# The inverse in the scan, as 32x32 blocks on four parts of the array

## What was changed

Levels 1 to 4 stay within blocks of BK = 32, so only the four diagonal 32x32 blocks (two of each direction) are kept, one on each strip of 32 partitions, 32 columns wide. `up` and `grow` become four matmuls of 32x32 per head on the strips instead of two of 64x64; VectorE's and ScalarE's operations on them become 128x256 instead of 128x512. The transposition after level 4 writes into `inv`, strip by strip. The last level computes the one off-diagonal 32x32 block of each direction, and ScalarE takes one of the two results. The column sums (`end`) are computed in strips of 32 columns, and `update(1)` and `advance(1)` move ahead of `gram(1)` and `take_g(1)`. TOP is 5, FROM are the strips that hold the first factor and TO the strips that the product is written to.

```diff
@@ tiles and constants
-    while n < C:
+    while n < BK:
...
-        Ym, T, TT = (sb(n, [P, PAIR, CH, C]) for n in ("Ym", "T", "TT"))
-        TT1, Ym1 = sb("TT1", [P, PAIR, CH, C]), sb("Ym1", [P, PAIR, CH, C])
+        Ym, T, TT = (sb(n, [P, PAIR, CH, BK]) for n in ("Ym", "T", "TT"))
+        TT1, Ym1 = sb("TT1", [P, PAIR, CH, BK]), sb("Ym1", [P, PAIR, CH, BK])
...
+        strip4 = [slice(BK * s, BK * s + BK) for s in range(P // BK)]
+        own = [slice(BK * (s % 2), BK * (s % 2) + BK) for s in range(P // BK)]
+        narrow = lambda b: ps[:, b, 0:CH * BK].rearrange("p (h c) -> p h c", c=BK)
+        FROM, TO = (0, 3), (1, 2)
@@ ScalarE
-                        act.activation(T[:, j], bank(2 + j), ACT.Copy).then_inc(t_done, 1)
+                        act.activation(T[:, j], narrow(2 + j), ACT.Copy).then_inc(t_done, 1)
+
+                    def take_top(j):
+                        act.wait_ge(t_ps, i * (TOP * PAIR) + (at_step(TOP, j) + 1))
+                        act.activation(inv[par][strip4[3], j, :, 0:BK], narrow(2 + j)[strip4[3]], ACT.Copy
+                                       ).then_inc(top1_done, 1)
...
+                    for j in range(PAIR if ahead else 0):
+                        take_top(j)
@@ VectorE
+                for b in range(2):
+                    dve.memset(inv[b][:], 0.0)
...
-                            dve.copy_predicated(TT1[half[z], j],
-                                                turned0[half[z]].bitcast(I32).unsqueeze(1).broadcast_to([C, CH, C]),
-                                                grams[half[z], :, C:P]).then_inc(g_done, 1)
+                            for s in (2 * z, 2 * z + 1):
+                                keep = turned0[strip4[s]].bitcast(I32).unsqueeze(1).broadcast_to([BK, CH, BK])
+                                taken = dve.copy_predicated(TT1[strip4[s], j], keep,
+                                                            grams[strip4[s], :, C + BK * (s % 2):C + BK * (s % 2) + BK])
+                            taken.then_inc(g_done, 1)
...
-                        dve.tensor_tensor(Ym[:, j], bank(j),
-                                          levels[:, l, :].unsqueeze(1).broadcast_to([P, CH, C]), ALU.mult
-                                          ).then_inc(ym_done, 1)
+                        elif l < TOP:
+                            dve.tensor_tensor(Ym[:, j], narrow(j),
+                                              levels[:, l, :].unsqueeze(1).broadcast_to([P, CH, BK]), ALU.mult
+                                              ).then_inc(ym_done, 1)
+                        else:
+                            dve.tensor_copy(Ym[:, j], narrow(j)).then_inc(ym_done, 1)
...
-                        dve.transpose(TT[:, j], T[:, j]).then_inc(tt_done, 1)
+                        if l < TOP - 1:
+                            dve.transpose(TT[:, j], T[:, j]).then_inc(tt_done, 1)
+                            return
+                        for s, rows_of in enumerate(strip4):
+                            turned = dve.transpose(inv[par][rows_of, j, :, own[s]], T[rows_of, j])
+                        turned.then_inc(tt_done, 1)
...
-                        dve.tensor_tensor(inv[par][:, j], bank(2 + j), TT[:, j], ALU.add).then_inc(top_done, 1)
+                        dve.tensor_copy(inv[par][strip4[0], j, :, BK:C], narrow(2 + j)[strip4[0]]).then_inc(top_done, 1)
...
+                    if behind:
+                        advance(1)
+                    if ahead:
                         take_g(1)
                         first_level(1)
-                    if behind and not ahead:
-                        advance(1)
...
-                        if l == 2 and behind:
-                            advance(1)
@@ TensorE
-                                for z in range(NZ):
-                                    mm = pe.matmul(ps[half[1 - z], bX, j * CH + h:j * CH + h + 1],
-                                                   lw[half[z], j, h * HD:(h + 1) * HD], ones[half[z], :],
-                                                   start=True, stop=True)
+                                for s in range(4):
+                                    z, at = 1 - s // 2, h * HD + BK * (s % 2)
+                                    mm = pe.matmul(ps[strip4[s], bX, j * CH + h:j * CH + h + 1],
+                                                   lw[half[z], j, at:at + BK], ones[half[z], :], start=True, stop=True)
...
-                            for z in range(NZ):
-                                mm = pe.matmul(bank(j)[half[z], h, :], G[par][half[z], j, z, h, C:P],
-                                               T[half[z], j, h, :], start=True, stop=True)
+                            for s in range(4) if l < TOP else FROM:
+                                to = s if l < TOP else TO[s // 2]
+                                cols = slice(C + BK * (to % 2), C + BK * (to % 2) + BK)
+                                mm = pe.matmul(narrow(j)[strip4[to], h, :], G[par][strip4[s], j, s // 2, h, cols],
+                                               T[strip4[s], j, h, :], start=True, stop=True)
...
-                            for z in range(NZ):
-                                o = bank(2 + j)[half[z], h, :]
+                            for s, rows_of in enumerate(strip4) if l < TOP else ():
+                                o = narrow(2 + j)[rows_of, h, :]
...
-                                    mm = pe.matmul(o, TT[half[z], j, h, :], Ym[half[z], j, h, :], start=False,
-                                                   stop=True, skip_group_check=True)
-                                else:
-                                    mm = pe.matmul(o, Ym[half[z], j, h, :], TT[half[z], j, h, :], start=True,
-                                                   stop=True)
+                                    mm = pe.matmul(o, TT[rows_of, j, h, :], Ym[rows_of, j, h, :], start=False,
+                                                   stop=True, skip_group_check=True)
+                            for s, to in zip(TO, FROM) if l == TOP else ():
+                                mm = pe.matmul(narrow(2 + j)[strip4[to], h, :], Ym[strip4[s], j, h, :],
+                                               inv[par][strip4[s], j, h, own[s]], start=True, stop=True)
...
+                    if behind:
+                        update(1)
+                    if ahead:
                         gram(1)
                     if behind:
-                        update(1)
                         read_out(1)
```

More of the change, by code:

```diff
@@ L154, in scan_constants @@
     levels = []
+    by_block = lambda m: np.concatenate([m[b:b + BK, b:b + BK] for b in range(0, C, BK)], 0)
     n = 1
-    while n < C:
+    while n < BK:
         up = (i[:, None] // (2 * n) == i[None, :] // (2 * n)) & (i[:, None] // n != i[None, :] // n)
-        levels.append(np.concatenate([(up & before[1 - z]).astype(np.float32) for z in range(NZ)], 0))
+        levels.append(np.concatenate([by_block((up & before[1 - z]).astype(np.float32)) for z in range(NZ)], 0))
         n *= 2
@@ L164 @@
 LEVELS = 6
+BK = 32
 TABLES = {"ident": [P, P], "before": [P, P], "before_e": [NE, NE], "rev": [P, NG + NE], "br": [P, DEPTH, NG + NE],
@@ L1380, in scan_phase @@
         mask = sb("mask", [P, NZ, P])
-        levels = sb("levels", [P, LEVELS, C])
-        eye2 = sb("eye2", [P, C])
+        levels = sb("levels", [P, TOP, BK])
+        eye2 = sb("eye2", [P, BK])
         ones = sb("ones", [P, 1])
@@ L1392, in scan_phase @@
         G = [sb(f"G{b}", [P, PAIR, NZ, CH, P]) for b in range(2)]
-        Ym, T, TT = (sb(n, [P, PAIR, CH, C]) for n in ("Ym", "T", "TT"))
-        TT1, Ym1 = sb("TT1", [P, PAIR, CH, C]), sb("Ym1", [P, PAIR, CH, C])
-        turned0 = sb("turned0", [P, C])
+        Ym, T, TT = (sb(n, [P, PAIR, CH, BK]) for n in ("Ym", "T", "TT"))
+        TT1, Ym1 = sb("TT1", [P, PAIR, CH, BK]), sb("Ym1", [P, PAIR, CH, BK])
+        turned0 = sb("turned0", [P, BK])
         inv = [sb(f"inv{b}", [P, PAIR, CH, C]) for b in range(2)]
@@ L1410, in scan_phase @@
             sem(n) for n in ("turned", "rac_done", "kbc_done", "g_ps", "g_done"))
-        y_ps, ym_done, t_ps, t_done, tt_done, top_done, t1_done = (
-            sem(n) for n in ("y_ps", "ym_done", "t_ps", "t_done", "tt_done", "top_done", "t1_done"))
+        y_ps, ym_done, t_ps, t_done, tt_done, top_done, top1_done, t1_done = (
+            sem(n) for n in ("y_ps", "ym_done", "t_ps", "t_done", "tt_done", "top_done", "top1_done", "t1_done"))
         x_ps, x_done, u_ps, u_done, out_ps, out_done, s_ps, s_done = (
@@ L1441, in _ @@
                 sp.dma_start(levels[:].rearrange("p l n -> p (l n)"), ins["k_levels"]).then_inc(c_in, 16)
+                for s in strip4:
+                    sp.dma_start(eye2[s], ins["k_ident"][0:BK, 0:BK]).then_inc(c_in, 16)
                 for z in range(NZ):
-                    sp.dma_start(eye2[half[z]], ins["k_ident"][0:C, 0:C]).then_inc(c_in, 16)
```

(39 more changed lines are left out.)

## The program it belongs to

```python
def step(S, inp):
    r_t, w_t, k_t, v_t, a_t, b_t = inp
    sa = jnp.einsum('bhvk,bhk->bhv', S, a_t)
    S = S * w_t[:, :, None, :] + sa[..., None] * b_t[:, :, None, :] + v_t[..., None] * k_t[:, :, None, :]
    y = jnp.einsum('bhvk,bhk->bhv', S, r_t) if emit else None
    return S, y
```

## The kernel as it stood

| | |
|---|---|
| time, median of 3 runs | 4762.15 us (4761.56 to 4767.82) |
| the profiled execution's own time | 4760.44 us |
| its span in the profile | 4758.6 us |
| PE busy | 4037.3 us (85%), 38,594 records |
| PEld busy | 2387.5 us (50%) |
| DVE busy | 2174.2 us (46%) |
| ACT busy | 1195.0 us (25%) |
| scan stage of the first layer, from its first to its last matmul of a level | 1052.8 us to within 1340 us |
| PE busy between 1052 and 1340 us | 259.81 us of 288.00, mean granted clock 0.96 |
| PE busy between 3350 and 3880 us (holds the second layer's scan) | 466.16 us of 530.00, mean granted clock 0.94 |

### Profiler output for the unedited kernel

One profiled execution on the slowest core, in us unless ns is written; L12 is line 12 of the kernel. 1 busy time (PEld: TensorE's weight loads), 2 busy tenths in 40 slices (PEclk: granted clock), 3 DMA queues, 4 the chain that ended last, 5 costly groups with the idle time before them and its releaser, 6 DMA issues. The chain is left out here.

```text
span 4758.6 us, 90001 instructions
## 1 busy us (share of the span) xinstructions
PE 4037.3 (85%) x38594; PEld 2387.5 (50%) x38594; DVE 2174.2 (46%) x2888; ACT 1195.0 (25%) x1971; POOL 509.4 (11%) x522
## 2 busy tenths in 40 slices
PE   4997979979999795999959979799689979588892
PEld 1443536658888353444324445466578865333340
DVE  1566337756666543111116754477466655310014
ACT  0221127732322110000012211377223222000001
POOL 0232310001000100000003423100000000000001
PEclk7999969989999897999979989899799989699996
DMA  8466440023232755998977764400322223688995
GB/s 337 145 193 204 135 112 22 25 89 117 92 119 71 283 232 227 401 404 354 395 312 210 225 199 139 103 26 18 125 60 65 86 94 126 258 369 364 403 427 227
DMA packets 250854, 927.52 MB, mean 195 GB/s; under 512 B 36916, under 2 KB 100340, under 8 KB 221824
## 3 DMA queue, kind: packets, MB, share of 16 engines
q1 hardware_dynamic: 204312, 751.07, 42.4%
q0 software_dynamic: 28704, 117.20, 8.6%
q10 hardware_dynamic: 17480, 53.95, 2.9%
HBM read 717.07 MB, written 165.77 MB: 186 GB/s over the span
## 5 line engine op out<-in xcount | busy, mean ns | idle before, releaser
L855 PE MATMUL ps<-w,hT 128*128 128x480 f32 (+3 forms) x2240 | 874.7, 550 | 1.4 <-ACT hT L641 1.4
L2693 PE MATMUL ps<-w,xT 128*32 128x512 f32 (+2 forms) x3104 | 674.2, 618 | 69.6 <-DMA w<-in_e_w 64.6
L855 PEld LDWEIGHTS ps<-w,hT 128*128 128x128 f32 x2240 | 430.9, 196 | 424.4 <-issue 401.4
L2636 DVE TENSOR_TENSOR sg<-sg,ps 128x512 f32<-128x512 f32 x46 | 31.6, 688 | 981.6 <-ACT sg L2424 981.6
L2693 PEld LDWEIGHTS ps<-w,xT 128*32 128x32 f32 (+2 forms) x3104 | 239.9, 138 | 465.2 <-issue 452.4
L1167 DVE TENSOR_REDUCE nm<-ps 128x1 f32<-128x1280 f32 (+1 forms) x216 | 295.9, 1370 | 136.3 <-PE ps L1258 136.3
L2693 PE MATMUL ps<-w,hT 128*32 128x512 f32 (+2 forms) x1552 | 324.9, 594 | 3.5 <-ACT hT L2415 3.5
L1258 PE MATMUL ps<-KT,qs 32*128 32x512 f32 (+3 forms) x1200 | 281.4, 586 | 49.8 <-DMA ident<-in_k_ident 23.5
L1125 ACT ACTIVATE work<-ps,nm 128x1280 f32<-128x1280 f32 (+1 forms) x216 | 265.8, 1231 | 96.6 <-DVE nm L1167 92.4
L2169 PE MATMUL ps<-w_out,yT 128*128 128x512 f32 x576 | 257.1, 605 | 14.8 <-ACT yT L2009 14.8
L619 ACT ACTIVATE po<-ps 128x480 f32<-128x480 f32 (+3 forms) x140 | 75.0, 538 | 623.1 <-PE ps L855 617.3
(11 more groups left out here) (332 smaller groups left out, 5322.9 us busy)
## 6 DMA issues: line engine op xcount, KB each, us to landing
w<-in_e_w SPq DMA_DIRECT2D x192, 2048.0 KB, 20.2
wt<-in_w_mod SPq DMA_DIRECT2D x8, 3072.0 KB, 24.8
w_mod<-in_w_mod POOLq DMA_DIRECT2D x3, 8192.0 KB, 30.3
s_ye<-yo ACTq DMA_DIRECT2D x46, 512.0 KB, 10.7
w<-in_w_in SPq DMA_DIRECT2D x12, 1920.0 KB, 16.1
ra<-s_scan SPq DMA_DIRECT2D x160, 128.0 KB, 2.8
kb<-s_scan SPq DMA_DIRECT2D x160, 128.0 KB, 2.9
s_ye<-zero POOLq DMA_DIRECT2D x68, 256.0 KB, 3.4
```

The lines of the kernel that those rows point to most:

```text
L855: mm = pe.matmul(ps[:, c, a - c0:b - c0], hT[i % 2][:, t, :], w[:, c, t, a - c0:b - c0], start=(t == 0), stop=(t == DT - 1))
L2693: mm = pe.matmul(ps[lo:hi, bank, :], xs[:, t, lo:hi], w[p % 3][:, t, cols], start=(t == 0), stop=(t == nt - 1), skip_group_check=len(tiles ...
```

## On the chip

Slower: a run takes 6.2% more time than it did.

| | before | after |
|---|---|---|
| time, median | 4763.47 us | 5058.34 us (5054.21 to 5064.72) |
| ratio to before | | 1.0619, interval 1.0600 to 1.0637 |
| PE records | 38,594 | 50,114 |
| mean granted clock over the span | 0.915 | 0.85 |
| one step of the scan (mean of the first layer, of the second) | 51.5, 51.6 us | 65.6, 66.3 us |

The kernel became 295 us slower. Twenty steps, each 14.4 us longer, make 288 of them. 11.6 us of the 14.4 lie in the levels of the inverse, 2.8 in the rest of the step. (In the trace of the kernel before, the first layer's scan runs from 1053 to 1544 us and the second's from 3386 to 3876 us; the stretch that ends at 1340 us, given above for the first layer, is only a part of it.)

What follows compares the result with a forecast made beforehand. TensorE was taken as the limit in the inverse's levels. Gains of 1.0 us in each of four levels and 1.3 us from the moved update gave 5.3 us a step, 106 us in all: about 4655 us, range 4575 to 4765.

Steps and rivals of the forecast that it cites:

- The step that failed: Levels one to four: 128 records at 12 ns make 1.5 us a batch, 3.0 to 3.1 us a level, gaining 1.0 us each.
- The price of a record: TensorE in levels one to four: a record on four parts with 32 columns estimated at 7 + 5 = 12 ns.
- The halved operations: VectorE and ScalarE in the levels (0.71, 0.65, 0.60 us before), taken at 60 to 65%, just fit into 3.0 to 3.1 us.
- The last level: End of the inverse: loses what it gains, as TensorE batches shrink but eight transpositions of one strip replace two.
- The way of ending slower: Levels: a record costs some 31 ns whatever its size, 4 us a batch, about 5060 us; slower given 0.20.
- The new order: Second state update leaves level three for before the second Gram product, where VectorE waits anyway: 1.3 us gained a step.
- The column sums: In each scan step: said to be off the path, with no gain counted.

## Review

### Why the prediction was wrong: the limit was the supply of instructions

The forecast was 4655 us, faster; measured were 5058.34 us against 4763.47, ratio 1.0619.

**The main cause.** The four narrow levels need twice the matmuls, and TensorE's program arrives in blocks of 256 instructions, 128 matmul records with their weight loads, one block every 3.6 to 4.0 us in the levels. Before, a level had 256 instructions and took 4.11 us: the supply was just fast enough and did not show. After, it has 512 and takes 7.43 us, with TensorE stopped for 1.5 to 2.1 us in mid-batch before each block. This is shown in four ways. First, each of the 151 stops in the levels ends 1.2 to 1.6 us after the end of a packet of the instruction queue (q8), each after a packet of its own, and this queue carried 90 packets of 16.4 KB more for the 23,040 instructions more. Second, with the matmuls of the narrow levels cut to a quarter, and the same columns through the array, a level took 2.36 us and the stops were gone but for one in 390 us. Third, 8 MB of extra loads in each step's levels, with no instruction of TensorE, VectorE or ScalarE changed, put the same stops, 2.4 and 3.1 us long, into the kernel before (70 us longer). Fourth, the old 64x64 levels, padded with one-column matmuls to the same number of instructions, show the stops 128 records apart too, and their part of a step went from 22.5 to 35.2 us, against 34.0 in the changed kernel (some 5.8 us of that are an estimate of the added matmuls' own time in the array). The padded levels ran at a mean granted clock of 0.93 and the changed kernel's at 0.53, so the low clock is not the cause.

**The step that failed** is the one from the price of a record to the time of a level: 128 records at 12 ns were taken as 1.5 us a batch, and two batches as 3.0 to 3.1 us a level, because TensorE's array was taken for the only limit. Before the change its batches did fill the level (2.03 and 2.08 us of 4.11), but a second limit lay 0.1 to 0.5 us below. The forecast counted records by their price in the array alone, and had no term for how many can be delivered: 7.43 us a level, where two batches at the 1.47 us of the first would be 2.9.

**The price of a record** was right: 12 ns were estimated, and the first batch of the levels, which came to its end before the first stop, took 1.47 us for 128, that is 11.5 ns, at a granted clock of 1.00.

**The halved operations** of VectorE and ScalarE were forecast to just fit into 3.0 to 3.1 us a level, and they do: with one matmul for four heads a level took 2.36 us. Whether the narrow levels with all their matmuls would reach the forecast 3.0 us without the limit was not measured. The supply alone allows no less than 3.6 to 4.0 us for 256 instructions; with one matmul for two heads a step took 52.4 us, no better than the 51.5 before.

**The last level** was forecast to lose what it gains. It lost more: from the last copy of level 4 to the finished inverse the kernel before takes 4.3 us a step, the changed kernel 5.1, and 6.05 with a quarter of the matmuls. The eight transpositions of one strip take 3.60 us together, where two of 0.71 stood before.

**The way of ending slower** that the prediction named, 31 ns for every record whatever its size, gave 5060 us (by its own 4 us a batch the sum is 5047) and hit the time by another mechanism. Records cost 11 to 17 ns in the bursts, 9.7 in the column sums (128 in 1.24 us), and the stops make up the rest: 3.8 us a block of 128 is 30 ns a record. That the number agreed does not make its reason right; it was luck.

**The new order** was right in sign and in its reason and, at 1.3 us a step, too small: alone, with the levels left as they were, it took the kernel to 4725 us, ratio 0.9927, 2.0 to 2.5 us a step. The levels gave 1.2 to 1.3 us of it, as forecast. The rest came from ahead of the levels, where it closed a gap behind which TensorE ran at the lower clock; the granted clock of a step's first part went from 0.94 to 1.00. In the changed kernel this gain is buried: the mean granted clock in the levels is 0.53, and two groups of the step's first part run at the lower clock as well, the first cumulative sums and the second Gram product. After the change:

```profile
1229.37 3.69 PE L1746 MATMUL ps<-lw,tri 64*128 64x512 f32 x8 [0.57 <-DVE inv L1689]
...
1253.47 3.60 PE L1779 MATMUL ps<-rac,kbc 64*128 64x128 f32 x32 [0.82 <-DVE TT L1656]
```

and with the order alone:

```profile
1180.51 1.99 PE L1720 MATMUL ps<-lw,tri 64*128 64x512 f32 x8 [0.89 <-DVE inv L1664]
...
1202.45 2.06 PE L1753 MATMUL ps<-rac,kbc 64*128 64x128 f32 x32
```

Together 3.2 us a step, about the difference between the first parts of the two kernels (31.6 against 28.2 us). That these two groups make that difference is argued from the sum, and no run takes them apart.

**The column sums** were rightly put off the path: going back to them in the changed kernel moved 5058 to 5056 us.

**Could it have been seen?** The trace of the kernel before had two such stops in its first step, while w_out was being loaded (and three, 2.9 us in all, in the second layer's scan):

```profile
1065.61 1.50 PE L1782 MATMUL ps<-Ym,TT 64*64 64x64 f32 x44 [0.15 <-DVE Ym L1653]
1068.85 0.80 PE L1782 MATMUL ps<-Ym,TT 64*64 64x64 f32 x20 [1.74 <-issue]
1069.48 2.03 PE L1767 MATMUL ps<-T,G 64*64 64x64 f32 x64
1071.67 1.49 PE L1782 MATMUL ps<-Ym,TT 64*64 64x64 f32 x43 [0.15 <-DVE Ym L1653]
1074.78 0.85 PE L1782 MATMUL ps<-Ym,TT 64*64 64x64 f32 x21 [1.62 <-issue]
```

A batch torn in two, with "issue" as the releaser, 20 + 64 + 43 = 127 records apart, was the sign that the supply was near its limit at 256 instructions in 4.11 us. The Trainium skill, page "Runtime: NRT & Kernel Launch", section "Instruction fetch mechanics", says that the sequencer fetches its instructions in blocks of 16 KiB, 256 instructions, by a DMA queue of its own, and that the cost of crossing a block's end is "mostly hidden". The traces here agree on the size (128 records, 16.4 KB). They do not agree that the cost is hidden where instructions are this short: 1.5 to 2.1 us a block.

The traces also split the 3.6 to 4.0 us of a block: 1.2 us from a restart to the start of the next packet, 1.0 to 1.4 us in the packet, and 1.3 to 1.4 us from its end to the next restart; under the extra loads only the first of the three grew. How far ahead blocks lie is bounded too: in the changed kernel TensorE ran at most 508 instructions between the landing of a packet and the next stop, so no more than two blocks were there. What stays open is what happens in the two times ahead of the packet and behind it.

### What to carry to other kernels

Before splitting matmuls into more and smaller ones, count instructions as well as array time: in this kernel a stretch of straight-line code could not pass 256 TensorE instructions (128 fp32 records) in less than 3.6 to 4.0 us, and a kernel that needs 256 in 4.1 us has no room left. In a trace look for batches torn in mid-count with "issue" as the releaser, for the distance between the tears in records, and for a packet of the instruction queue ahead of each restart; and check a change's parts alone, for here the reordering by itself made the kernel 0.7% faster (4725 us) while the whole was 6.2% slower.

### What was not expected of the hardware

- A busy DMA stops TensorE even where the data are all there: stops of 2.4 and 3.1 us in levels that need nothing from DMA, and up to 5.4 us in the changed kernel under the same load. The packet with the instructions took no longer; it started later.
- Even with nothing else on the DMA, a packet of 16.4 KB that takes 1.0 to 1.4 us was followed by the next only 3.5 to 3.9 us after its start.
- Small matmuls are cheap in a burst: 11.5 ns a record of 32x32 with 32 columns on four parts, 9.7 ns of 64x32 with one column, where 64x64 with one column took 31 ns (59 in 1.83 us).
- The granted clock was 0.53 in the levels of the changed kernel, with stops of 1.8 us in the median, and 1.00 in both halves of a step where the new order stood alone and TensorE had no such stops. Stops alone do not decide it: the padded levels, with stops of 0.9 us in the median, kept 0.93.
